# MLP up projection in half-size products: seven in place of eight per 256 features, in three of four passes

### What does this kernel compute?

```python
def _merge_mlp(x, att, ml, ga, gm, w_attn_br, w_mlstm_br, w_out, g_post_mix, g_pre_mlp, w_up, w_down, g_post_mlp):
    ...
    x = x + _rmsnorm(u @ w_out, g_post_mix)
    h = _rmsnorm(x, g_pre_mlp)
    f = jnp.square(jax.nn.relu(h @ w_up)) @ w_down
    return x + _rmsnorm(f, g_post_mlp)
```

### What does the change do?

In passes 1 to 3 the up projection is computed by Strassen's scheme (Winograd's variant). A unit is 256 features; its weights form four blocks (two halves of the 1024 rows, two of the features), and the tokens four blocks (two halves of the 576 tokens, two of the 1024 rows). Seven products, each of 12 matmuls of 288 columns (four row tiles, three part pairs), give the four corners; the plain form has eight. Each pass has four such units.

- Tokens: four sums of token blocks (`tok`) are formed once, during the down projection of pass 0: ten GpSimd operations of 128x1152 (`pool_tokens`), split by ScalarE and VectorE between weight steps.
- Weights: GpSimd forms four sums of 128x512 for each unit (`pool_sums`). Each unit has seven splits, prepared five products ahead (`PREP`). Five block loads (256 KB each, in rows of 512 bytes) feed a unit; the block 22 is loaded twice.
- Products accumulate in three banks per unit, which alternate between (5, 6, 7) and (3, 4, 2). ScalarE copies P1 out; VectorE forms corners between products; relu, square and the high copy are done for a whole unit on ScalarE, and the low part on VectorE.
- Pass 0 and all down projections keep their form. In the second half of a down projection the first five products of the next pass are split, in place of its first three steps.
- Loads of `b11`, `b12`, `b22` take the place of buffers no longer needed (`gB` is loaded after the last sum), and `x_back` is waited for as a whole.

Cut to its core:

```diff
+    tok = [pair(f"tok{j}", [P, KT // 2, HALFT], "R1") for j in range(4)]
...
+    b12 = sb("b12", [P, CH], F32, offset=RC)
+    b22 = sb("b22", [P, CH], F32, offset=RC + CH * 4)
...
+    UNITS = FB
+    UW = 2 * P
+    PREP = 5
+    RING0 = 40
+    TSUMS = 10
+    SLOT = {"P1": 4, "P6": 5, "P5": 6, "P2": 0, "P7": 1, "P4": 2, "P3": 3}
+    INNER = ("P6", "P5", "P2", "P7", "P1", "P4", "P3")
+    FINAL = ("P6", "P5", "P7", "P2", "P4", "P3")
...
+    def products():
+        seq = [("P1", 0)]
+        for j in range(UNITS):
+            for name in INNER if j < UNITS - 1 else FINAL:
+                seq.append((name, j + 1 if name == "P1" else j))
+        return seq
...
+    def unit_banks(j):
+        return (5, 6, 7) if j % 2 == 0 else (3, 4, 2)
...
+    def sp_unit(eng, n, i, j):
+        v = unit_no(i, j)
+        f0 = i * D + j * UW
+        def block(kh, fh):
+            return w_up[kh * CH:(kh + 1) * CH, f0 + fh * P:f0 + (fh + 1) * P].rearrange("(k p) f -> p k f", p=P)
+        def into(buf):
+            return buf.rearrange("p (k f) -> p k f", k=KT // 2)
+        if v:
+            before = (i, j - 1) if j else (i - 1, UNITS - 1)
+            eng.wait_ge(sem("x_split"), extra_no("P1", *before) + 1)
+            eng.wait_ge(sem("t_sum"), TSUMS + 2 * v - 1)
+            eng.dma_start(into(b11[:, :]), block(0, 0)).then_inc(sem("b_in"), 16)
+            eng.wait_ge(sem("w_in1"), 16 * (use_of("P7", *before) + 1))
+        else:
+            eng.wait_ge(sem("x_sum"), TILES)
+            eng.dma_start(into(b11[:, :]), block(0, 0)).then_inc(sem("b_in"), 16)
+        eng.dma_start(into(b12[:, :]), block(0, 1)).then_inc(sem("b_in"), 16)
+        eng.dma_start(into(b22[:, :]), block(1, 1)).then_inc(sem("b_in"), 16)
+        if j:
+            eng.wait_ge(sem("w_in2"), 16 * (use_of("P4", i, j - 1) + 1))
+        eng.wait_ge(sem("w_split0"), use_of("P2", i, j))
+        eng.dma_start(into(w32[:, 0, :]), block(1, 0)).then_inc(sem("w_in0"), 16)
+        eng.wait_ge(sem("w_split3"), use_of("P3", i, j))
+        eng.dma_start(into(w32[:, 3, :]), block(1, 1)).then_inc(sem("w_in3"), 16)
...
+    def pool_tokens(eng):
+        A11, A12, A21, A22 = ([half_of(kh, h, part).bitcast(F32) for part in range(2)]
+                              for h, kh in ((0, 0), (0, 1), (1, 0), (1, 1)))
+        odd, even = rl[:, 0:4, :], rl[:, 4:8, :]
+        eng.wait_ge(sem("hid_low"), 16)
+        eng.tensor_tensor(odd, A21[0], A22[0], ALU.subtract).then_inc(sem("t_sum"), 1)
+        eng.wait_ge(sem("t_sum"), 1)
+        eng.tensor_tensor(odd, odd, A21[1], ALU.add).then_inc(sem("t_sum"), 1)
+        eng.wait_ge(sem("t_sum"), 2)
+        eng.tensor_tensor(odd, odd, A22[1], ALU.subtract).then_inc(sem("t_sum"), 1)
+        eng.wait_ge(sem("t_sum"), 3)
+        eng.tensor_tensor(even, odd, A11[0], ALU.subtract).then_inc(sem("t_sum"), 1)
+        eng.wait_ge(sem("t_sum"), 4)
+        eng.tensor_tensor(even, even, A11[1], ALU.subtract).then_inc(sem("t_sum"), 1)
+        eng.wait_ge(sem("t_sum"), 5)
+        eng.wait_ge(sem("t_low"), 1)
+        eng.tensor_tensor(odd, even, A12[0], ALU.add).then_inc(sem("t_sum"), 1)
+        eng.wait_ge(sem("t_sum"), 6)
+        eng.tensor_tensor(odd, odd, A12[1], ALU.add).then_inc(sem("t_sum"), 1)
+        eng.wait_ge(sem("t_low"), 2)
+        eng.tensor_tensor(even, A11[0], A21[0], ALU.subtract).then_inc(sem("t_sum"), 1)
+        eng.wait_ge(sem("t_sum"), 8)
+        eng.tensor_tensor(even, even, A11[1], ALU.add).then_inc(sem("t_sum"), 1)
+        eng.wait_ge(sem("t_sum"), 9)
+        eng.tensor_tensor(even, even, A21[1], ALU.subtract).then_inc(sem("t_sum"), 1)
...
+    TOKS = (0, 1, 3, 2)
+    def token_high(eng, m):
+        eng.wait_ge(sem("t_sum"), (3, 5, 7, 10)[m])
+        eng.activation(tok[TOKS[m]][0], rl[:, 4 * (m % 2):4 * (m % 2) + 4, :], ACT.Copy)\
+           .then_inc(sem("turned_high"), 1)
+    def token_low(eng, m):
+        eng.wait_ge(sem("turned_high"), 4 * TILES + m + 1)
+        eng.tensor_tensor(tok[TOKS[m]][1], rl[:, 4 * (m % 2):4 * (m % 2) + 4, :], tok[TOKS[m]][0].bitcast(F32),
+                          ALU.subtract).then_inc(sem("t_low"), 1)
...
+    def pool_sums(eng):
+        for i in range(1, FB):
+            for j in range(UNITS):
+                v = unit_no(i, j)
+                eng.wait_ge(sem("b_in"), 48 * (v + 1))
+                if v:
+                    eng.wait_ge(sem("x_split"), 3 * v)
+                eng.tensor_tensor(t1s[:, :], b11[:, :], b12[:, :], ALU.add).then_inc(sem("t_sum"), 1)
+                eng.wait_ge(sem("t_sum"), TSUMS + 2 * v + 1)
+                eng.tensor_tensor(t2s[:, :], t1s[:, :], b22[:, :], ALU.add).then_inc(sem("t_sum"), 1)
+                eng.wait_ge(sem("w_split1"), use_of("P7", i, j))
+                eng.tensor_tensor(w32[:, 1, :], b12[:, :], b22[:, :], ALU.add).then_inc(sem("w_in1"), 16)
+                eng.wait_ge(sem("t_sum"), TSUMS + 2 * v + 2)
+                eng.wait_ge(sem("w_split2"), use_of("P4", i, j))
+                eng.wait_ge(sem("w_in0"), 16 * (use_of("P2", i, j) + 1))
+                eng.tensor_tensor(w32[:, 2, :], t2s[:, :], w32[:, 0, :], ALU.add).then_inc(sem("w_in2"), 16)
+        eng.wait_ge(sem("w_in1"), 16 * (use_of("P7", FB - 1, UNITS - 1) + 1))
...
     def pe_mlp(eng, n):
         def body(i, last):
-            features_chunk(eng, n, h2T, KT, early={EARLY_UP - 1: last_turn} if i == 0 else ())
-            features_chunk(eng, n, h2T, KT)
+            if i == 0:
+                features_chunk(eng, n, h2T, KT, early={EARLY_UP - 1: last_turn})
+                features_chunk(eng, n, h2T, KT)
+            else:
+                pe_units(eng, n, i)
             tokens_chunk(eng, n, hid, KT, lambda k: eng.wait_ge(sem("hid_low"), i * 16 + 2 * k + 2))
...
+    def pe_units(eng, n, i):
+        A11, A12, A22 = ([half_of(kh, h, part) for part in range(2)] for h, kh in ((0, 0), (0, 1), (1, 1)))
+        S1, S2, S3, S4 = tok
+        if i == 1:
+            eng.wait_ge(sem("t_low"), 4)
+        def product(name, j, bank, left, first):
+            slot, use = SLOT[name], use_of(name, i, j)
+            if name in EXTRA:
+                eng.wait_ge(sem("x_split"), extra_no(name, i, j) + 1)
+            else:
+                eng.wait_ge(sem(f"w_split{slot}"), use + 1)
+            w = (high_of(slot), low_of(slot))
+            for k in range(KT // 2):
+                for c, a in THREE:
+                    mm = eng.matmul(ps[:, bank, 0:HALFT], w[a][:, k * P:(k + 1) * P], left[c][:, k, :],
+                                    start=(first and k == 0 and (c, a) == THREE[0]),
+                                    stop=(k == KT // 2 - 1 and (c, a) == THREE[-1]), skip_group_check=not first)
+            if name in EXTRA:
+                mm.then_inc(sem("x_used"), 1)
+            else:
+                mm.then_inc(sem(f"w_used{slot}"), 1)
+                n[f"slot{slot}"].add()
+        for name, j in products():
+            v = unit_no(i, j)
+            ca, cb, cd = unit_banks(j)
+            if name == "P1":
+                fill(eng, n, cd)
+                product(name, j, cd, A11, True)
+            elif name == "P6":
+                fill(eng, n, ca)
+                product(name, j, ca, S2, True)
+            elif name == "P5":
+                fill(eng, n, cb)
+                product(name, j, cb, S1, True)
+            elif name == "P2":
+                eng.wait_ge(sem("p1_out"), v + 1)
+                product(name, j, cd, A12, False)
+            elif name == "P7":
+                eng.wait_ge(sem("corner"), 3 * v + 1)
+                product(name, j, ca, S3, False)
+            elif name == "P4":
+                eng.wait_ge(sem("corner"), 3 * v + 2)
+                product(name, j, ca, A22, False)
+            else:
+                eng.wait_ge(sem("corner"), 3 * v + 3)
+                product(name, j, cb, S4, False)
...
+    def act_units(eng, n, i):
+        def rest(j):
+            cb = unit_banks(j)[1]
+            eng.wait_ge(sem(f"free{cb}"), n[f"free{cb}"].value())
+            eng.activation(rl[:, 4 * (j % 2) + 1:4 * (j % 2) + 4, :], rl[:, 4 * (j % 2) + 1:4 * (j % 2) + 4, :],
+                           ACT.Relu).then_inc(sem("hid_sq"), 1)
+        def square(j):
+            eng.wait_ge(sem("hid_sq"), 16 + 2 * unit_no(i, j) + 1)
+            eng.activation(corners(j), corners(j), ACT.Square).then_inc(sem("hid_sq"), 1)
+        def high(j):
+            eng.wait_ge(sem("hid_sq"), 16 + 2 * unit_no(i, j) + 2)
+            eng.activation(hid[0][:, 2 * j:2 * j + 2, :], by_feature(j), ACT.Copy).then_inc(sem("hid_high"), 1)
+        seq = products()
+        for s, (name, j) in enumerate(seq):
+            v = unit_no(i, j)
+            ca, cb, cd = unit_banks(j)
+            if s + PREP < len(seq):
+                ahead, of = seq[s + PREP]
+                product_high(eng, n, ahead, i, of)
+            elif name == "P2":
+                w_high(eng, n)
+                w_high(eng, n)
+            elif name == "P4":
```

(234 more changed lines are left out.)

56 lines of the change are left out of this document (22 added, 34 removed).

### What did one profiled run look like?

One profiled execution on the slowest core, in us unless ns is written; L12 is line 12 of the kernel. 1 busy time (PEld: TensorE's weight loads), 2 busy tenths in 40 slices (PEclk: granted clock), 3 DMA queues, 4 the chain that ended last, 5 costly groups with the idle time before them and its releaser, 6 DMA issues.

```text
span 1104.2 us, 20854 instructions
## 1 busy us (share of the span) xinstructions
PE 1070.5 (97%) x7672; PEld 913.8 (83%) x7672; DVE 564.0 (51%) x1227; ACT 449.4 (41%) x1022; POOL 131.8 (12%) x232
## 2 busy tenths in 40 slices
PE   7999999999999999999999998999999999999997
PEld 7987878887777777777789887998898899889985
DVE  5244535545675655556555657443344334443456
ACT  5353233324554455555543355432134123412441
POOL 4003111221001033333330100100000000000000
PEclk9999999999999999999999999999999999999999
DMA  6522214234135799999974531222222222222222
GB/s 202 152 70 58 66 49 144 59 85 125 49 91 184 207 333 341 330 339 333 309 208 128 170 106 52 90 85 80 87 77 87 82 81 77 86 86 77 77 87 85
DMA packets 89648, 150.02 MB, mean 136 GB/s; under 512 B 9405, under 2 KB 35522, under 8 KB 89554
## 3 DMA queue, kind: packets, MB, share of 16 engines
q1 hardware_dynamic: 75040, 103.83, 30.5%
q0 software_dynamic: 13120, 44.08, 11.8%
q10 hardware_dynamic: 1394, 0.83, 0.3%
HBM read 141.62 MB, written 7.10 MB: 135 GB/s over the span
## 4 chain that ended last, share of the span: by engine, by line
PE 78%; DVE 9%; DMA 4%; issue 3%; ACT 3%; SPq 1%; POOLq 1%; POOL 0%; ACTq 0%; DVEq 0%
PE ps L462 28%; PE ps L497 18%; PE ps L897 7%; PE ps L470 5%; PE ps L1931 4%; PE ps L913 3%; DMA kring<-in_cache_k_dram 3%; PE ps L435 2%; PE ps L1940 1%; PE ps L1972 1%; DVE xn L552 1%; PE ps L1061 1%; PE ps L1081 1%; SPq L1896 1%; DVE w L347 1%
## 5 line engine op out<-in xcount | busy, mean ns | idle before, releaser
L347 DVE TENSOR_TENSOR w<-w,w 128x512 fp32r<-128x512 f32 (+1 forms) x240 | 168.1, 707 | 297.6 <-ACT w L336 293.2
L336 ACT ACTIVATE w<-w 128x512 fp32r<-128x512 f32 (+1 forms) x240 | 145.4, 613 | 332.0 <-PE ps L470 178.3
L497 PE MATMUL ps<-h2T,w 128*128 128x288 f32 x1536 | 208.3, 296 | 2.8 <-DVE wide L2545 1.7
L497 PEld LDWEIGHTS ps<-h2T,w 128*128 128x128 f32 x1536 | 205.4, 188 | 5.8 <-DVE wide L2545 2.4
L462 PE MATMUL ps<-w,hid 128*128 128x512 f32 x672 | 161.6, 389 | 0.0
L462 PE MATMUL ps<-w,hT 128*128 128x512 f32 x576 | 146.2, 403 | 1.8 <-ACT ri L818 1.8
L462 PEld LDWEIGHTS ps<-w,hid 128*128 128x128 f32 x672 | 125.9, 188 | 26.1
L462 PEld LDWEIGHTS ps<-w,hT 128*128 128x128 f32 x576 | 106.5, 191 | 27.1 <-issue 5.2
L897 PE MATMUL ps<-hT,w 128*128 128x288 f32 x768 | 126.7, 307 | 0.0
L897 PEld LDWEIGHTS ps<-hT,w 128*128 128x128 f32 x768 | 105.0, 188 | 12.3 <-issue 11.6
L1898 POOL DMA_DIRECT2D vring<-in_cache_v_dram x128 | 68.8, 538 | 171.8 <-issue 171.8
(11 more groups left out here) (360 smaller groups left out, 1296.2 us busy)
## 6 DMA issues: line engine op xcount, KB each, us to landing
kring<-in_cache_k_dram SPq DMA_DIRECT2D x128, 256.0 KB, 4.0
vring<-in_cache_v_dram POOLq DMA_DIRECT2D x128, 256.0 KB, 4.4
w<-in_w_in_dram SPq DMA_DIRECT2D x88, 256.0 KB, 2.9
w<-in_w_up_dram SPq DMA_DIRECT2D x64, 256.0 KB, 2.8
w<-in_w_down_dram SPq DMA_DIRECT2D x64, 256.0 KB, 2.8
w<-in_w_out_dram SPq DMA_DIRECT2D x16, 256.0 KB, 3.0
x<-in_x_prompt_dram SPq DMA_DIRECT2D x4, 512.0 KB, 6.8
sC<-in_state_C_dram POOLq DMA_DIRECT2D x1, 2048.0 KB, 11.8
```

The source lines that it names most:

```text
L336: eng.activation(spread(w_hi, n, j, width), together(w32, n, j, width), ACT.Copy)\
L347: eng.tensor_tensor(spread(w_lo, n, j, width), together(w32, n, j, width), spread(w_hi, n, j, width).bitcast(F32), ALU.subtract).then_inc( ...
L497: mm = eng.matmul(ps[:, b, 0:HALFT], w[a][:, j, i * P:(i + 1) * P], right[c][:, k, h * HALFT:(h + 1) * HALFT], start=(k == 0 and (c, a) == ...
```

### How fast was the old version?

| | us |
|---|---|
| Time, median of three runs (1102.94 to 1107.04) | 1105.88 |
| Span of the profiled execution | 1104.2 |
| TensorE (PE) busy | 1070.5 |
| TensorE weight loads (PEld) | 913.8 |
| VectorE (DVE) busy | 564.0 |
| ScalarE (ACT) busy | 449.4 |
| GpSimd (POOL) busy | 131.8 |
| Up projection, 1536 matmuls of L497 on h2T (mean 296 ns each, overlapping) | 208.3 |

### What was predicted before the run?

TensorE was taken to set the time where the change acts, with VectorE at or just over it afterwards. From 1105.9 us, 21 us of gain came off and 7 us of costs were added: 1092 us, between 1084 and 1105.

### Faster or slower?

Run time went down by 1.5%.

| | before | after |
|---|---|---|
| Time, median (lowest to highest), us | 1106.35 (1102.94 to 1107.04), 4 runs | 1088.99 (1086.46 to 1090.3), 4 runs |
| Ratio after to before (95% interval) | | 0.985 (0.9829 to 0.9871) |
| Span of the profiled execution, us | 1104.2 | 1088.7 |
| TensorE busy, us | 1070.5 | 1051.5 |
| VectorE busy, us | 564.0 | 638.2 |

The kernel is 17.4 us faster by the medians, and 15.5 us by the two profiled spans. The two profiled runs took 1105.88 and 1090.3 us, 15.6 us apart; the second is the slowest of the four runs of the kernel after.

The account below looks back on a forecast made before the run.

Parts of the forecast that it names:

- A unit (256 features) falls from 12.8 to 11.2 us, 19.2 us in all.: Up projection, three passes of four: removing 12 of 96 matmuls per 256 features saves 1.6 us, in twelve units.
- The products start in banks that the down projection does not use, and so without the wait for VectorE's last sum, which gives 1.7 us.: Start of the products in three passes: a wait of 0.58 us for VectorE's last sum goes three times, 1.7 us.
- The stated upper bound of 21 us for the gain: Three passes: 19.2 us from removed matmuls and 1.7 us from vanished bank waits, at most 21 us gained.
- VectorE loses 2 to 3 us per unit to GpSimd's weight sums and needs 11.2 to 12.1 us.: Units: four GpSimd sums of 1.03 us keep out VectorE's two-SBUF-input operations, putting VectorE at or just over TensorE's 11.2 us.
- TensorE waits 2 us per pass for it, 6 us in all.: Passes with seven products: TensorE waits on VectorE, held up by GpSimd's sums, charged at 2 us per pass, 6 us.
- the lead: Units: five split products prepared ahead absorb part of VectorE's 2 to 3 us loss per unit; no separate size given.
- The token sums of pass 0 cost 1 us, beside idle engines.: Down projection of pass 0: a GpSimd chain of about 20 us runs beside idle engines and costs 1 us.
- 7 us were charged: Costs set against the gain: 6 us of TensorE waits in the passes and 1 us for pass 0's token sums.

### Why was the prediction right in its total and wrong in two terms?

The main cause of the measured outcome is the number of matmuls. TensorE bounds the up projection before and after, at 0.133 us for a matmul of 288 columns, and the change takes 12 of 96 away per 256 features, twelve times. With the matmuls of an eighth product issued again, and nothing else changed, the kernel took 1107.14 us against 1105.8 us for the kernel before: the gain was gone.

- *A unit (256 features) falls from 12.8 to 11.2 us, 19.2 us in all.* Right. The up projection of a pass takes 44.67 us for 336 matmuls, 11.17 us per unit, and 51.07 us with the eighth product.
- *The products start in banks that the down projection does not use, and so without the wait for VectorE's last sum, which gives 1.7 us.* Right in kind, too small: the new order of banks is worth 1.5 us per pass, 4.6 us in all (a pass with the matmuls of an eighth product issued again took 101.90 us against 103.44 us before). At the start, twelve matmuls took 2.33 us instead of 1.60. The other 0.8 us fell later in the up projection; 0.55 us of them are idle weight loads in its middle, where TensorE came back to banks that ScalarE was still emptying. The stated upper bound of 21 us for the gain was therefore none: the three passes gained 23.8 us.
- *VectorE loses 2 to 3 us per unit to GpSimd's weight sums and needs 11.2 to 12.1 us.* The mechanism was right, the size too large. It lost 1.6 us per unit (its splits rose from 0.69 to a mean of 0.92 us, and fell back to 0.69 us with the weight sums left out), and its work for a unit came to 10.3 us.
- *TensorE waits 2 us per pass for it, 6 us in all.* This step failed. The matmuls of the products waited 0.0 us, because 10.3 us of VectorE's work fit into TensorE's 11.17 us. With the weight sums left out the kernel took 1090.68 us, no less than the 1088.99 us with them: the loss stayed in VectorE's idle time. I had given the lead, by which splits are prepared five products ahead of TensorE, the credit for absorbing a part. It absorbs little: with a lead of three, the three passes took 2.1 us more, and the kernel took 1089.94 us.
- *The token sums of pass 0 cost 1 us, beside idle engines.* This term was mis-sized, and by the very mechanism that I had read from the kernel before, where a VectorE split of 0.69 us took 7.11 us while GpSimd ran eight operations back to back. There are ten GpSimd operations of 128x1152, 29.4 us of work where I had put 20, and VectorE did one operation beside each. It came late to the sums that free TensorE's next bank: TensorE waited 4.98 us and then ran twelve matmuls at the lower clock, 2.3 us more. With the token sums left out the kernel took 1083.15 us, 5.8 us less; with each cut in two it took 1084.3 us. Without the sums the down projection of pass 0 was still 1.5 us longer than before the change, beside VectorE's own new work. I had counted engines' shares of the stretch, which were low, and not how long one operation keeps the other engine out.

That the total came out 3 us from the forecast is partly luck, as the two misses nearly cancel: 7 us were charged, almost all of it to waits that did not come, and 7.8 us were lost in pass 0. The bank order gave 2.9 us more than I had counted. By the traces' own terms, with 0.6 us lost ahead of the MLP: 19.2 + 4.6 - 7.8 - 0.6 = 15.4 us. The medians say 17.4 us. The profiled run of the kernel after took 1090.3 us, 1.3 us over its median, and that of the kernel before 1105.88 us, 0.5 us under its median; that is most of the difference.

### What carries over to other kernels?

Where one engine sets the pace and the others have idle time, fewer instructions on that engine are worth their full length. Here this held though VectorE's work in the MLP rose from 185.7 to 261.2 us. Before moving elementwise work to GpSimd, look at the length of one operation before you look at GpSimd's total: a VectorE operation with two SBUF inputs was held up for about one GpSimd operation each time, 2.7 us per split beside sums of 3.0 us and 1.45 us beside sums of 1.8 us. These sums had a wait between them. In the kernel before, eight without one let no VectorE operation in for 7.11 us; no run here tells whether the missing wait is the reason. Check above all the places where VectorE frees a PSUM bank for TensorE. There TensorE lost 5 us to waiting, though GpSimd's sums were done 20 us before pass 1 began.

### What did the runs show of the hardware that I had not expected?

- A GpSimd sum of 128x512 with two plain inputs took 1.28 us at its shortest, where the operation of the same shape in the kernel before, a product whose second input is a broadcast, took 1.03 us. Beside VectorE's splits it took up to 1.75 us, and once 2.41 us. I had costed the weight sums at 1.03 us.
- TensorE's granted clock can fall after a wait of 2.5 us, and not always. Ahead of the up projection of pass 0, TensorE waited 2.54 us before the change and 2.55 us after it, in the same place. Before, the granted clock stayed at 1.00 from 680 to 684 us; after, it was 0.64 in those 4 us, and the first 48 matmuls took 7.68 instead of 6.56 us. All seven traces have this wait, of 2.53 to 2.55 us: in two of them the 48 matmuls took 6.56 us, in five 7.14 to 7.68 us. What it costs is less than 1.1 us, since small waits behind it vanish: from the end of the wait to the down projection, the kernel after took 57.23 us, and the same code, in the trace with the token sums in halves, 56.47 us at the upper clock. So up to 0.8 us of difference between two traces may come from this alone. In all four traces with a wait of 4.95 to 4.98 us in the down projection, the twelve matmuls of 512 columns behind it took 4.89 to 5.20 us instead of 2.88. The Trainium skill, "TensorE: Matmul & The Clock Gate", section "What's actually happening", tells of a free-running activity window, by which the cost of a slow start varies from run to run; these seven traces agree with that.
